# A hybrid convolution and feed-forward block on eight cores: order of the first loads and of the first input-projection units

## The diff under test

SyncE's x tiles 4 and 5 are issued once tile 3 has landed, and tiles 6 and 7 once weight chunk 3 has landed; before, all four were issued once tile 1 had landed. GpSimd issues weight chunk 1 behind x tile 0 instead of tile 1, chunk 2 behind tile 1 and the others behind tile 2. ScalarE runs one small sigmoid early, and does the sigmoids of units 0, 1 and 2 ahead of the squares of tiles 4, 5 and 6 to 7. GpSimd computes the reciprocal roots of tiles 4 to 7 one at a time. VectorE does tile 4's normalise behind unit 0, tile 5's behind unit 1, tiles 6 and 7's behind unit 2, and builds the convolution's weights later. TensorE computes unit 0 in halves of 256 tokens, woven between the transposes, with fewer filler matmuls (`keep_busy`).

```diff
@@ -161,7 +161,7 @@
     M_SH, M_ST, M_STD, M_RS = 51, 83, 99, 115
     F_SS, F_STD, F_RS = 131, 147, 163
     G_SH, G_ST, G_STD, G_RS = 179, 211, 227, 243
-    X_HALF = 260
+    X_HALF, X_WARM = 260, 264
 
     def scol(c, np_=128):
         return stats[0:np_, c:c + 1]
@@ -287,21 +287,23 @@
         pool.affine_select(out=mask_v, in_=mask_v, pattern=[[8, 16], [0, NPH]], compare_op=ALU.is_ge, fill=0.0,
                            base=7, channel_multiplier=-1).then_inc(s_mask, 1)
 
+        pool.wait_ge(d_x[0], 16)
+        load_bchunk(1)
         pool.wait_ge(d_x[1], 16)
-        load_bchunk(1)
+        load_bchunk(2)
         pool.wait_ge(d_x[2], 16)
-        for j in range(2, 8):
+        for j in range(3, 8):
             load_bchunk(j)
 
 
         def x_rs(p):
-            cols = slice(2 * p + 4, 2 * p + 6)
+            i, nc = (4 + p, 1) if p < 4 else (2 * p, 2)
             ss, ln, rs = stats[:, X_SS:X_SS + 16], stats[:, X_LN:X_LN + 16], stats[:, X_RS:X_RS + 16]
-            pool.wait_ge(s_xsq, 2 * p + 7)
-            pool.tensor_scalar(out=ln[:, cols], in0=ss[:, cols], scalar1=1.0 / D, scalar2=EPS_RMS, op0=ALU.mult,
-                               op1=ALU.add).then_inc(s_xms, 1)
+            pool.wait_ge(s_xsq, i + nc + 1)
+            pool.tensor_scalar(out=ln[:, i:i + nc], in0=ss[:, i:i + nc], scalar1=1.0 / D, scalar2=EPS_RMS,
+                               op0=ALU.mult, op1=ALU.add).then_inc(s_xms, 1)
             pool.wait_ge(s_xms, p + 1)
-            pool.tensor_tensor(out=rs[:, cols], in0=ln[:, cols], in1=stats[:, X_HALF:X_HALF + 2],
+            pool.tensor_tensor(out=rs[:, i:i + nc], in0=ln[:, i:i + nc], in1=stats[:, X_HALF:X_HALF + nc],
                                op=ALU.pow).then_inc(s_xrs, 1)
 
         def copy_g(m):
@@ -322,15 +324,18 @@
         def after_copy(m):
             for t in X_AT:
                 if m == X_AT[t]:
-                    x_rs(2 * t - 2)
+                    x_rs(2 * t)
                 if m == X_AT[t] + 1:
-                    x_rs(2 * t - 1)
+                    x_rs(2 * t + 1)
 
         pool.wait_ge(s_half, 1)
         copy_g(0)
         x_rs(0)
         x_rs(1)
         for m in range(1, 8):
+            if m == 2:
+                x_rs(2)
+                x_rs(3)
             if m >= 2:
                 keep_history(m - 2)
             copy_g(m)
@@ -386,11 +391,14 @@
         sp.dma_start(out=meta_sb, in_=meta_d.rearrange("(t r) d -> r t d", r=NPH)).then_inc(d_meta, 16)
         for i in range(4):
             load_x(i)
+        sp.dma_start(out=parT[:, :], in_=par_d).then_inc(d_par, 16)
+        sp.wait_ge(d_x[3], 16)
+        load_x(4)
+        load_x(5)
         sp.dma_start(out=cw, in_=cw_d).then_inc(d_cw, 16)
-        sp.dma_start(out=parT[:, :], in_=par_d).then_inc(d_par, 16)
-        sp.wait_ge(d_x[1], 16)
-        for i in range(4, 8):
-            load_x(i)
+        sp.wait_ge(d_wb[3], 16)
+        load_x(6)
+        load_x(7)
 
 
         def copy_g(m):
@@ -489,18 +497,18 @@
         pe.wait_ge(s_fill, 1)
         pe.wait_ge(s_onesr, 2)
         keep_busy(9)
-        x_tr(0)
-        for n in range(1, 5):
-            x_tr(n)
-            keep_busy(3)
-
-
         def glu_v(m):
             if m >= 2:
                 pe.wait_ge(s_glu, m - 1)
             else:
                 pe.wait_ge(s_gain, 2)
             proj(banks[m % 2], wb[2 * (m % 4)], xnT, NMETA + m // 4 * 512, 512, s_bv)
+
+        def first_half(bank, w, half):
+            for k in range(KD):
+                mm = pe.matmul(bank[:, 256 * half:256 * half + 256], w[:, k, :],
+                               xnT[:, k, NMETA + 256 * half:NMETA + 256 * half + 256], start=(k == 0), stop=(k == KD - 1))
+            return mm
 
         def glu_g(m):
             if m >= 2:
@@ -534,22 +542,44 @@
                                        start=(k == 0), stop=(k == NK - 1))
             mm.then_inc(s_bz, 1)
 
+        x_tr(0)
+        x_tr(1)
+        keep_busy(1)
+        pe.wait_ge(d_wb[0], 16)
+        pe.wait_ge(s_xT, 1)
+        glu_meta(0, 0, s_bvm)
+        keep_busy(1)
+        x_tr(2)
+        keep_busy(2)
+        x_tr(3)
+        pe.wait_ge(s_gain, 2)
+        pe.wait_ge(s_xT, 3)
+        first_half(banks[0], wb[0], 0)
+        x_tr(4)
+        pe.wait_ge(d_wb[1], 16)
+        glu_meta(0, 1, s_bgm)
+        first_half(banks[2], wb[1], 0)
+        pe.wait_ge(s_xT, 5)
+        first_half(banks[0], wb[0], 1).then_inc(s_bv, 1)
+        first_half(banks[2], wb[1], 1).then_inc(s_bg, 1)
         for m in range(NU):
             cc, tg = m % 4, m // 4
-            if cc == 0:
+            if cc == 0 and tg >= 1:
                 pe.wait_ge(s_xT, 4 * tg + 5)
-            if tg == 0:
+            if tg == 0 and m >= 1:
                 pe.wait_ge(d_wb[2 * cc], 16)
                 glu_meta(cc, 0, s_bvm)
-            glu_v(m)
+            if m >= 1:
+                glu_v(m)
             for t in X_AT:
                 if m == X_AT[t] + 4:
                     x_tr(4 * t + 3)
                     x_tr(4 * t + 4)
-            if tg == 0:
+            if tg == 0 and m >= 1:
                 pe.wait_ge(d_wb[2 * cc + 1], 16)
                 glu_meta(cc, 1, s_bgm)
-            glu_g(m)
+            if m >= 1:
+                glu_g(m)
             if m == 2:
                 x_tr(5)
                 x_tr(6)
@@ -773,16 +803,19 @@
             act.wait_ge(s_zb, 2 * m + 2)
             act.activation(out=dst, in_=zb[:, cc, tg * 512:(tg + 1) * 512], func=AF.Square).then_inc(s_sq, 1)
 
-        act.wait_ge(d_cw, 16)
-        act.activation(out=cw_bf, in_=cw, func=AF.Copy).then_inc(s_cwb, 1)
-        x_sq(5)
-        x_sq(6)
+        act.wait_ge(s_half, 1)
+        act.activation(out=stats[:, X_WARM:X_WARM + 1], in_=stats[:, X_HALF:X_HALF + 1], func=AF.Sigmoid)
         act.wait_ge(d_par, 16)
         for m in range(NU):
             if m < 4:
                 glu_meta(m)
             glu(m)
-            if m == 0:
+            if m < 2:
+                x_sq(5 + m)
+            if m == 1:
+                act.wait_ge(d_cw, 16)
+                act.activation(out=cw_bf, in_=cw, func=AF.Copy).then_inc(s_cwb, 1)
+            if m == 2:
                 x_sq(7)
                 x_sq(8)
             for t in X_AT:
@@ -927,7 +960,7 @@
 
         def x_norm(n):
             i = n - 1
-            dve.wait_ge(s_xrs, n + 1 if n < 5 else 6 + (i - 4) // 2)
+            dve.wait_ge(s_xrs, n + 1 if n < 9 else 10 + (i - 8) // 2)
             if n == 0:
                 dve.wait_ge(s_gain, 2)
                 dve.scalar_tensor_tensor(out=xn_meta, in0=meta_sb, scalar=scol(X_RS + 16, NMETA),
@@ -964,10 +997,6 @@
                               in0=mask_v.unsqueeze(1).broadcast_to([128, NGR * NK, 16, NPH]),
                               in1=cw_bf[:, NPH * c0:NPH * (c0 + NGR * NK)].rearrange("p (i r) -> p i r", r=NPH).unsqueeze(
                                   2).broadcast_to([128, NGR * NK, 16, NPH]), op=ALU.mult).then_inc(s_w4, 1)
-
-        conv_weights(0)
-        conv_weights(1)
-
 
         def glu(m):
             dve.wait_ge(s_sig, m + 1)
@@ -1014,17 +1043,18 @@
                 glu_meta(m)
             glu(m)
             if m == 0:
-                conv_weights(2)
                 x_norm(5)
+            if m == 1:
                 x_norm(6)
-            if m == 1:
-                x_norm(7)
-                x_norm(8)
             if m == 2:
                 x_copy(5)
                 x_copy(6)
+                conv_weights(0)
+                x_norm(7)
+                x_norm(8)
             if m == 3:
-                conv_weights(3)
+                for cc in range(1, 4):
+                    conv_weights(cc)
             for t in X_AT:
                 if m == X_AT[t] + 1:
                     x_norm(4 * t + 1)
```

## The computation

```python
def mixer(xn, w_in, conv_a_w, conv_b_w, conv_b_bias, ln_b_gain, ln_b_bias, w_out):
    h = jnp.einsum("btd,de->bte", xn, w_in)
    b_gate, c_gate, h_a, glu_val, glu_gate = jnp.split(h, [W_A, 2 * W_A, 3 * W_A, 3 * W_A + W_B], axis=-1)
    y_a = b_gate * causal_depthwise_conv(c_gate * h_a, conv_a_w)          # 3 taps
    g = glu_val * jax.nn.sigmoid(glu_gate)
    z = causal_depthwise_conv(g, conv_b_w) + conv_b_bias.astype(g.dtype)  # 31 taps
    y_b = jax.nn.silu(layer_norm(z, ln_b_gain, ln_b_bias))
    return jnp.einsum("bte,ed->btd", jnp.concatenate([y_a, y_b], axis=-1), w_out)

    # reference: h = [meta tokens, x]
    mix = mixer(rms_norm(h, pre_mix_norm[l]), w_in[l], ...)
    h = h + rms_norm(mix, post_mix_norm[l])
    ff = swiglu(rms_norm(h, pre_ffn_norm[l]), w_gate[l], w_up[l], w_down[l])
    h = h + rms_norm(ff, post_ffn_norm[l])
    return h[:, N_META:, :]
```

## Baseline

| what | value |
|---|---|
| time, median of 3 runs | 721.32 us (718.83 to 721.37) |
| the profiled execution's own time | 720.64 us |
| its span on the slowest core | 719.1 us (711.1 to 719.1 over the cores) |
| TensorE matmul busy | 698.0 us (97%) |
| VectorE, ScalarE, GpSimd busy | 288.8, 232.7, 131.7 us |
| TensorE busy, 0 to 80 us from the start | 66.02 of 80 us |
| DMA, whole span | mean 107 GB/s |

### Its profile

The page is one execution under the profiler, slowest core; times in us unless marked ns, Lnnn a source line. Parts: engine busy times, 40 slices in busy tenths (PEclk is TensorE's granted clock), DMA queues, the critical chain, the costliest instruction groups (busy, mean ns, idle before and its releaser), DMA issues.

```text
span 719.1 us, 11489 instructions; the slowest of 8 cores (711.1 to 719.1 us)
## 1 busy us (share of the span) xinstructions
PE 698.0 (97%) x3889; PEld 328.4 (46%) x3889; DVE 288.8 (40%) x492; ACT 232.7 (32%) x520; POOL 131.7 (18%) x257
## 2 busy tenths in 40 slices
PE   6798999999999999999999999999999999999996
PEld 3454554544445444444444444444444444444442
DVE  3456734788867841221112344423111221113332
ACT  5436544564566531111111333212111111112111
POOL 3254751110113232222111100001111111000000
PEclk9999999999999999999999999999999999999999
DMA  7999773555439999777754543314455455301111
GB/s 169 197 236 222 163 164 91 104 96 102 72 70 189 197 172 176 117 113 120 116 82 70 87 89 88 88 59 87 74 74 80 70 86 75 44 0 59 60 58 58
DMA packets 51469, 76.86 MB, mean 107 GB/s; under 512 B 14147, under 2 KB 26563, under 8 KB 51412
## 3 DMA queue, kind: packets, MB, share of 16 engines
q0 software_dynamic: 23648, 48.97, 42.2%
q1 hardware_dynamic: 27764, 27.16, 14.2%
HBM read 90.92 MB, written 8.39 MB: 138 GB/s over the span
## 4 chain that ended last, share of the span: by engine, by line
PE 84%; DMA 7%; DVE 3%; issue 3%; ACT 2%; SPq 0%; DVEq 0%; POOL 0%; ACTq 0%; POOLq 0%
PE bank L455 58%; PE bank L703 21%; DMA sb_w_out<-w_in 3%; PE bank L532 2%; DMA sb_wr<-w_up 2%; DMA sb_y<-x 2%; ACT sb_xn L710 1%; DMA sb_h<-x 1%; PE bank L659 1%; ACT sb_h L873 1%; PE bank L462 1%; DVE sb_xn2T L1162 1%; DVE sb_h L1151 0%; DVE sb_sq L1077 0%; DVE sb_xn L917 0%
## 5 line engine op out<-in xcount | busy, mean ns | idle before, releaser
L455 PE MATMUL bank<-sb_xn2T,sb_wr 128*128 128x512 bf16 x1408 | 304.4, 379 | 0.3 <-DMA sb_wr<-w_up 0.3
L455 PEld LDWEIGHTS bank<-sb_xn2T,sb_wr 128*128 128x128 bf16 x1408 | 137.7, 98 | 166.6 <-issue 0.7
L1180 DVE TENSOR_TENSOR sb_actb<-bank,sb_sring 128x512 bf16<-128x512 f32 x88 | 60.9, 692 | 238.6 <-PE bank L455 237.2
L703 PE MATMUL bank<-sb_w_down,sb_actb 128*128 128x512 bf16 x704 | 152.3, 379 | 0.0
L902 ACT ACTIVATE sb_sring<-bank 128x512 f32<-128x512 f32 x88 | 52.5, 597 | 243.6 <-PE bank L455 243.6
L703 PEld LDWEIGHTS bank<-sb_w_down,sb_actb 128*128 128x128 bf16 x704 | 68.9, 98 | 83.1
L455 PE MATMUL bank<-sb_xnT,sb_wr 128*128 128x512 bf16 (+1 forms) x448 | 85.9, 349 | 0.0
L259 POOL DMA_DIRECT2D sb_wr<-w_gate x44 | 23.2, 528 | 275.0 <-PE bank L455 270.2
L455 PE MATMUL bank<-sb_xnT,sb_w_out 128*128 128x512 bf16 x256 | 58.9, 379 | 1.2 <-DVE sb_xnT L948 1.2
L455 PEld LDWEIGHTS bank<-sb_xnT,sb_wr 128*128 128x128 bf16 x448 | 38.7, 98 | 44.7 <-issue 0.8
L659 PE MATMUL bank<-sb_w_out,sb_y 128*128 128x512 bf16 x256 | 56.7, 379 | 0.1
(11 more groups left out here) (103 smaller groups left out, 463.2 us busy)
## 6 DMA issues: line engine op xcount, KB each, us to landing
sb_wr<-w_gate POOLq DMA_DIRECT2D x44, 256.0 KB, 3.6
sb_wr<-w_up POOLq DMA_DIRECT2D x44, 256.0 KB, 4.9
sb_y<-x SPq DMA_DIRECT2D x16, 512.0 KB, 11.5
sb_h<-x POOLq DMA_DIRECT2D x16, 512.0 KB, 10.0
out<-sb_h SPq DMA_DIRECT2D x15, 512.0 KB, 2.6
sb_w_down<-w_down POOLq DMA_DIRECT2D x22, 256.0 KB, 7.0
sb_g4mem<-sb_gt SPq DMA_DIRECT2D x64, 67.0 KB, 3.4
sb_g4mem<-sb_gt POOLq DMA_DIRECT2D x64, 67.0 KB, 3.5
```

Source lines behind the costliest of these rows:

```text
L455: mm = pe.matmul(bank[:, 0:ncol], w[:, k, :], src[:, k, col0:col0 + ncol], start=(k == 0), stop=(k == KD - 1))
L703: mm = pe.matmul(banks[bank_d(g) + dh][:, :], actb[:, f, j * 128:(j + 1) * 128], w_down[:, f, dh * 512:(dh + 1) * 512], start=(f == 0), st ...
L1180: dve.tensor_tensor(out=actb[:, f, t2 * 512:(t2 + 1) * 512], in0=bank_u(n)[:, :], in1=sring[n % 2][:, :], op=ALU.mult).then_inc(s_act, 1)
```

## Timing with the edit

The kernel needs nearly the same time, 0.32% more.

| | before | changed |
|---|---|---|
| time, median of 21 runs each | 718.0 us (lowest 716.68) | 720.81 us (lowest 719.18) |
| span of the profiled execution, slowest core | 719.1 us | 718.8 us |
| span, mean over the cores | 714.6 us | 716.6 us |

The ratio is 1.0032, 95% interval 1.0021 to 1.0043: the change made the kernel about 0.3% slower. Two of the 21 executions of the changed kernel took far longer (754.51 and 843.15 us), with the four cores of one half of the chip at a lower clock; the ratio leaves them out. The 721.32 us told earlier was the median of three runs; over 21 runs the same kernel has 718.0 us.

The account below looks back on a forecast made before the run. The prediction took the kernel as bound by TensorE, which waits for data in the first 70 us where the change acts. It summed 721.3 - 2.3 = 719.0 us, with a range of 714.8 to 722.6 us.

Parts of the forecast that it names:

- the matter is decided at unit 8: At unit 8, the first needing x tiles 8 to 11: it moves only as far as tile 11's landing moves.
- TensorE reaches unit 4 some 4 to 5 us sooner: Units 0 to 2: most of 4.16 us chunk waits goes; unit 0's useful work starts 1 to 2 us earlier.
- a third to a half of it lasts: Of unit 4's 4 to 5 us, about 2 us lasts; the rest becomes TensorE idle time between units 5 and 8.
- The strongest way to end slower: Late x tiles 6 and 7 block ScalarE and VectorE; unit 4 starts later, tile 11 is queued later, some 724 us.

## Looking back

### Why the prediction was wrong

**Main cause.** The change was forecast to save about 2 us, and it cost 0.3% (ratio 1.0032, 1.0021 to 1.0043). The cause is the new order of loads, and chiefly that x tiles 4 to 7 are held back behind x tile 3 and weight chunk 3. With that hold taken out of the changed kernel, the ratio to the kernel before was 1.0004 (0.9993 to 1.0015); with all loads in the old order it was 0.9984 (0.9956 to 1.0012). The new loads put into the kernel before cost 0.56% (ratio 1.0056, 1.0036 to 1.0076). These are times of the slowest core. In the span averaged over the cores the loss was 1.5 to 1.8 us for the whole change (by which runs of the kernel before are taken), 1.0 us (0.5 to 1.6) without the hold, and 0.6 us (0.1 to 1.0) for the new order of work with the old loads. So in the mean the hold is roughly half of the loss, and the rest goes with the early chunks and the order of work. In the traces the hold made tile 7 land at 38.5 us instead of 30.7, and tiles 8 to 11, which come behind it in the same queue, landed 1.4 to 2.5 us later than before although they were issued 2.2 to 3.7 us earlier. The measured 720.81 us lies near the forecast 719.0 us by luck alone: the sum started from 721.3 us, a median of three runs, where 21 runs gave 718.0 us.

**That the matter is decided at unit 8: right for this change.** The prediction said that unit 8, the first to read tiles 8 to 11, starts about 12.1 us behind the square of tile 11 and moves only as far as that tile's landing. It was 12.1 to 12.3 us on all cores before and on seven of eight after the change (13.4 us on the eighth, where TensorE itself was late), and from there to the end it was 649.7 and 649.5 us in the mean. The landing moved by 2.1 us and the mean span by 2.0 us. The step has a limit: with tiles 8 to 11 put ahead of the product copies, tile 11 landed 4.4 us earlier and the kernel was 0.9% slower than the one before, as a convolution then waited for the copies and the granted clock fell. The landing rules only while the work ahead of it on ScalarE and TensorE is on time.

**That TensorE reaches unit 4 some 4 to 5 us sooner: wrong.** It reached it 1.4 us later (44.8 against 43.4 us, mean over the cores). The prediction took 4.16 us of chunk waits and 1 to 2 us at unit 0 as gain, and put the wait for the tiles behind the chunks at nothing. The 4.16 us was that of one core; the mean over the cores was 2.5 us before and 0.6 us after the change. Against this gain of 1.9 us, the waits of TensorE for normalised tiles grew from 2.6 to 7.2 us in the mean. The loads are not all of it: with all loads in the old order and the new order of work kept, unit 4 started at 45.6 us, with 3.1 us of chunk waits and 4.1 us of waits for normalised tiles. So the new order of work, which was to bring 1 to 2 us, brought none at unit 4.

**That a third to a half of it lasts: wrong, and this set the sign.** The reasoning in front of it was sound: the DMA share was above 1 from 40 to 60 us, the change moves no byte away, so with full engines an earlier issue buys little. From that followed about zero; the sum took 2.3 us all the same. What came was 2.1 us in the other direction: tile 11, issued 3.6 us earlier, landed at 54.8 us instead of 52.6. Why it landed later stays open in part. Until it landed, 13.11 MB moved at 250 GB/s after the change and 12.98 MB at 258 GB/s before it; 0.13 MB at 250 GB/s is 0.5 us, and the lower rate over 50 us is 1.6 us. But these are single executions, in which the cores ranged from 243 to 266 GB/s after and from 245 to 269 GB/s before, and the kernel with all loads in the old order moved 12.84 MB at 252 GB/s without being slower. So it is not shown that the new order of loads makes the same bytes slower. The page "DMA: Bandwidth & Descriptors" of the Trainium skill, section "Rules for kernel authors", says that DMAs spread over several issuing engines run on the same 16 DMA engines and interleave. By that rule, chunks from GpSimd's queue and tiles from SyncE's are one supply, and the traces agree: with half of seven chunks' bytes left out of GpSimd's queue, tile 11 on SyncE's queue landed 3.8 us earlier.

**The strongest way to end slower: half right.** It named the late tiles 6 and 7 and a later start of unit 4, and both came. It also held that tile 11 would be queued later, for 724 us in all (0.4% more). Tile 11 was queued 3.6 us earlier, at 39.4 us, and the loss was 0.3%. The earlier issue took both halves of the change: the new order of work with the old loads queued tile 11 at 43.4 us, and the new loads with the old order of work at 48.9 us. That last kernel is the one this warning describes: the issue of tile 8 moved from 31.3 to 37.1 us, the DMA share on one core fell to 0.27, and the ratio was 1.0056. The error is the sum, which had the late tiles only as a rival and left their cost at zero in the likeliest case.

**What stays open.** How much of the start is bound by bytes and how much by the issue of the tiles is not settled by one number. With only half of each of seven weight chunks loaded, 1.8 MB less to read, the changed kernel's tile 11 landed 3.8 us earlier, not the 5 to 6 us that full engines were expected to give, and the time was 0.9983 (0.9958 to 1.0008) of that of the kernel before. Open too is how the hold's share divides between the later landing of tile 11 and the rest, as the only trace without the hold is of an execution 6.7 us above the median of that kernel.

### What to carry to other kernels

Where the DMA engines are full at the start of a kernel, expect a new order of loads to trade one wait for another: here 1.9 us less for weight chunks against 4.6 us more for normalised tiles. Follow the load that is put last to the unit that needs it, and past it to the loads queued behind it, before counting the wait that goes away as gain. Take such a wait from all cores, since the slowest core of one execution had 4.16 us of it, another 0.5 us, and the mean was 2.5 us. Compare a forecast with a baseline of many runs: the first median, of three runs, was 3 us above that of 21 runs, more than the whole effect. When the work on an engine stands in program order, a load that lands earlier helps only if what stands ahead of its first use is on time too.

### What the runs showed of the hardware

From 38 to 42 us TensorE was busy 3.96 of 4 us before and 1.54 of 4 us after the change, in the mean over the cores. From 42 to 46 us the granted clock was then 1.00 of full before and 0.77 after. It was lower after the change also from 16 to 22 us, 0.69 against 0.87, where TensorE had been busy about as long in the 5 us ahead (2.21 against 2.07 us); what lowered it there is not shown. Each mean below 1.00 is a mixture of the two levels, 2.4 and 1.2 GHz. On core 7 the 32 matmuls of a convolution took 1.76 us at 43.14 us from the start:

```profile
43.14 1.76 PE L540 MATMUL bank<-sb_g4mem,sb_w 128*32 128x256 bf16 x32
...
49.32 1.06 PE L540 MATMUL bank<-sb_g4mem,sb_w 128*32 128x256 bf16 x32
```

against 1.06 us at full clock. Just before, from 30 to 40 us, TensorE had been busy 6.28 of 10 us. It did not set the end on this core: unit 8 still started 12.1 us behind the square of tile 11. On core 6, where the clock granted from 42 to 46 us was 0.50, it started 13.4 us behind it.
